# Residual scaling on GpSimd and a second DMA add in the down projection of a two-layer trunk

### What does this kernel compute?

```
  h = x @ w_in   (one combined input projection, columns split among head groups)
  head group A: chunked gMLP spatial gating;  head group B: sliding-window (128) GQA with rotary and sinks
  x = LayerNorm(alpha * x + concat(A, B) @ w_out)
  x = LayerNorm(alpha * x + ConvFFN(x))   ConvFFN: up-proj (2 x 2816) -> causal conv (w=3) -> gelu(g)*u -> down
```

```
    y = jnp.einsum('btf,fd->btd', jax.nn.gelu(g, approximate=False) * u, w_down)
    x = layer_norm(DEEPNORM_ALPHA * x + y, ln2_g, ln2_b)
```

### What does the change do?

The gain and bias of the first LayerNorm are scaled by `ALPHA` once on ScalarE (`scaled_gains`), and the `residual` multiply (and the bias add of tile 8) goes from VectorE to GpSimd, between its DMA issues. The four `sum_join` additions of VectorE are replaced by a second DMA add `R_U3C`, issued behind `R_U3B`, with a last join (`J_C21`) that waits for it. The `z` rows of the top half are read back three steps earlier, the output rows of the top half are written after all loads of the last steps, and the split of step 2 and the second sample part sit elsewhere in the loops of ScalarE and VectorE. Index constants of the semaphores change with it and are left out below.

```diff
...
-R_P1T, R_U3B, RADDS = 1, 2, 2
+R_P1T, R_U3B, R_U3C, RADDS = 1, 2, 3, 3
 P1_EV = 6
...
                         z_back(l, NB)
-                    elif 9 <= s < 13:
-                        z_back(l, s - 9)
+                    elif 6 <= s < 10:
+                        z_back(l, s - 6)
                     elif 23 <= s < 27:
...
                         down_block(l, s - 4)
-                    if 66 <= s < 76 and s % 2 == 0:
-                        y_rows(l, TOP[(s - 66) // 2])
                     if s == 5:
...
                     pair_in(l + 1, 0)
-                for t in [5] + BY_DVE:
+                for t in TOP + [5] + BY_DVE:
                     y_rows(l, t)
...
+            def residual(l, t):
+
+                rz, q = rzd[t][0:tokens(t), :], tokens(t)
+                if t == NB:
+                    pool.wait_ge(S["gain_ok"], 4 * l + 2)
+                pool.wait_ge(S[zb_of(t)], zb_count(l, t))
+                pool.tensor_tensor(rz, rz, gain[0][0:q, :], ALU.mult).then_inc(S["xp"], 1)
+                if t == NB:
+                    pool.wait_ge(S["xp"], xp_n(l, NB))
+                    pool.tensor_tensor(rz, rz, gain[1][0:q, :], ALU.add).then_inc(S["xp"], 1)
+
...
                     pool.wait_ge(S["joins"], JOINS * l + J_U3 + 4)
-                    out, src = rz_bot[:, :, HT:D], un
+                    out, src = rz_bot[:, :, HT:D] if which == R_U3B else rz_bot[:, :, 0:HT], un
                 pool.dma_start(out, src, accum_op=ALU.add).then_inc(S["radd"], 16)
...
                 act_add(l, KP - 2, 1)
+                residual(l, NB)
                 act_add(l, KP - 2, 2)
                 act_add(l, KP - 1, 0)
+                residual(l, 0)
                 act_add(l, KP - 1, 1)
+                residual(l, 1)
                 weight_add(l, T_1, 0)
+                residual(l, 2)
                 act_add(l, KP - 1, 2)
+                residual(l, 3)
                 weight_add(l, T_1, 1)
...
                     weight_add(l, T_2, g)
+                    residual(l, 4 + g)
                 weight_add(l, T_3, 0)
+                residual(l, 7)
                 weight_add(l, T_3, 1)
...
                 residual_add(l, R_U3B)
+                residual_add(l, R_U3C)
                 if l < DEPTH - 1:
...
                 if l and t in (0, 4):
-                    act.wait_ge(S["radd"], 16 * (RADDS * (l - 1) + (R_U3B if t else R_P1T)))
+                    act.wait_ge(S["radd"], 16 * (RADDS * (l - 1) + (R_U3C if t else R_P1T)))
                 src = x_bank(l, t).rearrange("p b (k t) -> p b k t", t=P)[:, :, :, 0:tokens(t)]
...
+            def scaled_gains(l):
+
+                act.wait_ge(S["gain_landed"], 64 * l + 32)
+                for n in range(2):
+                    act.activation(gain[n][:], gain[n][:], ACT.Copy, scale=ALPHA).then_inc(S["gain_ok"], 1)
+                act.activation(identr[:], ident[:], ACT.Copy).then_inc(S["gain_ok"], 1)
+
             def row_hi(l):
-                act.activation(identr[:], ident[:], ACT.Copy).then_inc(S["gain_ok"], 1)
                 act.wait_ge(S["p1_ev"], P1_EV * l + 5)
-                act.activation(dbh[:], gain[1][:, HT:D], ACT.Copy, scale=ALPHA).then_inc(S["gain_ok"], 1)
+                act.activation(dbh[:], gain[1][:, HT:D], ACT.Copy).then_inc(S["gain_ok"], 1)
...
                     else:
-                        for s in range(3):
+                        for s in range(2):
                             down_hi(l, s)
...
                 for s in range(NST):
-                    if 3 <= s + 2 < NST:
+                    if s + 2 < NST:
                         down_hi(l, s + 2)
                         act_hi(l, s + 2)
-                    if s == 1:
+                    if s == 0:
                         gelu(l, FT - 1)
+                    elif s == 1:
+                        sample_hi(l, 1)
                     elif s == 3:
-                        sample_hi(l, 1)
-                    elif s == 4:
                         negated(l, KP - 1, 1)
                     elif s == 6:
+                        scaled_gains(l)
                         sample_hi(l, 2)
...
-            def residual(l, t):
-
-                rz, q = rzd[t][0:tokens(t), :], tokens(t)
-                dve.wait_ge(S["gain_landed"], 64 * l + 32)
-                dve.wait_ge(S[zb_of(t)], zb_count(l, t))
-                dve.scalar_tensor_tensor(out=rz, in0=rz, scalar=ALPHA, in1=gain[0][0:q, :], op0=ALU.mult, op1=ALU.mult).then_inc(S["xp"], 1)
-                if t == NB:
-                    dve.wait_ge(S["xp"], xp_n(l, NB))
-                    dve.scalar_tensor_tensor(out=rz, in0=gain[1][0:q, :], scalar=ALPHA, in1=rz, op0=ALU.mult, op1=ALU.add).then_inc(S["xp"], 1)
-
...
                 dve.wait_ge(S["d_tile"], 4 * (l * NP + P_1) + i + 1)
-                dve.scalar_tensor_tensor(out=p1[:, i, :], in0=gain[1][:, 0:HT], scalar=ALPHA, in1=ps[:, PX[i], :], op0=ALU.mult, op1=ALU.add)\
-                    .then_inc(S["p1_ev"], 1)
+                dve.tensor_tensor(p1[:, i, :], ps[:, PX[i], :], gain[1][:, 0:HT], ALU.add).then_inc(S["p1_ev"], 1)
...
-                dve.wait_ge(S["gain_ok"], 2 * (l + 1))
-                dve.scalar_tensor_tensor(out=dbl[:], in0=gain[1][:, HT:D], scalar=ALPHA, in1=dbh[:].bitcast(F32), op0=ALU.mult, op1=ALU.subtract)\
-                    .then_inc(S["p1_ev"], 1)
+                dve.wait_ge(S["gain_ok"], 4 * (l + 1))
+                dve.tensor_tensor(dbl[:], gain[1][:, HT:D], dbh[:].bitcast(F32), ALU.subtract).then_inc(S["p1_ev"], 1)
...
                 dve.wait_ge(S["d_tile"], 4 * (l * NP + p) + i + 1)
-                if j == J_VB:
+                if j in (J_C11, J_VT, J_P6):
+                    dve.wait_ge(S["joins"], JOINS * l + {J_C11: J_P1, J_VT: J_P3, J_P6: J_VT}[j] + i + 1)
+                elif j == J_VB:
                     dve.wait_ge(S["xp"], xp_n(l, t) + 1)
-                elif j == J_P3:
-                    dve.wait_ge(S["radd"], 16 * (RADDS * l + R_P1T))
-                else:
-                    dve.wait_ge(S["joins"], JOINS * l + {J_C11: J_P1, J_VT: J_P3, J_P6: J_VT, J_C21: J_H0}[j] + i + 1)
+                else:
+                    dve.wait_ge(S["radd"], 16 * (RADDS * l + {J_P3: R_P1T, J_C21: R_U3C}[j]))
                 rz = half_of(t, half)
...
-
-            def sum_join(l, i):
-
-                dve.wait_ge(S["joins"], JOINS * l + J_U3 + i + 1)
-                dve.wait_ge(S["xp"], xp_n(l, 4 + i) + 1)
-                rz = half_of(4 + i, 0)
-                dve.tensor_tensor(rz, rz, un[:, i, :], ALU.add).then_inc(S["joins"], 1)
...
                     if last:
-                        for s in range(1, 3):
-                            down_lo(l, s)
-                            act_lo(l, s)
+                        down_lo(l, 1)
+                        act_lo(l, 1)
                     if f:
...
                 for s in range(NST):
-                    if 3 <= s + 2 < NST:
+                    if s + 2 < NST:
                         down_lo(l, s + 2)
...
                         conv_up(l, FT - 1)
+                        sample_lo(l, 1)
                     elif s == 2:
...
                         rows_copy(l, FT - 1)
-                    elif s == 3:
-                        sample_lo(l, 1)
                     elif s == 6:
...
                         sample_lo(l, 3)
-                    elif s == 9:
-                        residual(l, NB)
                     elif s == 10:
...
                         row_step(l)
-                    elif 13 <= s < 17:
-                        residual(l, s - 13)
-                    elif 17 <= s < 21:
-                        first_join(l, s - 17)
+                    elif 16 <= s < 20:
+                        first_join(l, s - 16)
                         if s == 18:
...
                         stats(l, TOP[s - 24], 0)
-                    elif 29 <= s < 32:
-                        residual(l, s - 25)
                     elif s == 32:
                         sample_part(l, 2, 1, P_SAMP[P_3])
-                    elif s == 36:
-                        residual(l, 7)
                     elif s in (33, 34):
...
                             third(l, i)
-                    elif s in (67, 69, 74, 75):
-                        sum_join(l, (67, 69, 74, 75).index(s))
                     elif s in (71, 73):
...
                             stats(l, 4 + s - 71 + i, 1)
```

More of the change, by code:

```diff
@@ L65 @@
 P_SAMP = {P_1: PY[3], P_2: PX[0], P_3: PY[0], P_5: PX[0]}
-J_S1, J_P1, J_S2, J_C11, J_S3, J_P3, J_S5, J_VT, J_VB, J_P6, J_U2, J_U3, J_H0, J_C21, JOINS = 0, 4, 8, 10, 14, 16, 20, 22, 26, 30, 34, 38, 42, 46, 50
+J_S1, J_P1, J_S2, J_C11, J_S3, J_P3, J_S5, J_VT, J_VB, J_P6, J_U2, J_U3, J_C21, JOINS = 0, 4, 8, 10, 14, 16, 20, 22, 26, 30, 34, 38, 42, 46
 DORD = [0, 1, 2, 3, 8, 4, 5, 6, 7]
```

### What did one profiled run look like?

One profiled execution on the slowest core, in us unless ns is written; L12 is line 12 of the kernel. 1 busy time (PEld: TensorE's weight loads), 2 busy tenths in 40 slices (PEclk: granted clock), 3 DMA queues, 4 the chain that ended last, 5 costly groups with the idle time before them and its releaser, 6 DMA issues.

```text
span 2258.9 us, 35379 instructions
## 1 busy us (share of the span) xinstructions
PE 2142.2 (95%) x13884; PEld 1930.6 (85%) x13884; DVE 1591.7 (70%) x2112; ACT 1041.1 (46%) x1859; POOL 811.1 (36%) x516
## 2 busy tenths in 40 slices
PE   7999999899999999899999999989999999999995
PEld 7997677899999998788788866779999999977884
DVE  1477767877777777666736687577777777767575
ACT  3226755544443444345522277564434434444552
POOL 1115245645545542101221242446455455400101
PEclk9999999999999999999999999999999999999998
DMA  5303166145555548987761212642554554599965
GB/s 159 87 20 82 36 195 181 60 125 143 128 131 136 137 129 262 274 246 185 182 165 48 53 46 87 181 154 69 135 142 120 139 145 119 131 327 265 227 159 158
DMA packets 253951, 325.83 MB, mean 144 GB/s; under 512 B 39889, under 2 KB 158417, under 8 KB 253713
## 3 DMA queue, kind: packets, MB, share of 16 engines
q1 hardware_dynamic: 223288, 261.70, 36.7%
q0 software_dynamic: 30496, 61.87, 16.8%
HBM read 217.65 MB, written 98.03 MB: 140 GB/s over the span
## 4 chain that ended last, share of the span: by engine, by line
PE 68%; DVE 14%; DMA 6%; ACT 5%; issue 3%; POOL 2%; SPq 0%; ACTq 0%; DVEq 0%; POOLq 0%
PE ps L2684 35%; PE ps L2364 10%; PE ps L2776 9%; PE ps L2623 5%; DMA rz_top<-gain 2%; PE ps L2427 1%; PE ps L2800 1%; PE ps L2507 1%; DMA rz_bot<-un 1%; DMA araw<-f_scr 1%; DVE al L1954 1%; DVE bnst L1643 1%; DVE dl L1950 1%; POOL bl L973 1%; PE ps L2522 1%
## 5 line engine op out<-in xcount | busy, mean ns | idle before, releaser
L2684 PE MATMUL ps<-bt,bh 128*128 128x272 f32 (+1 forms) x3520 | 593.3, 290 | 16.3 <-DVE bt L1859 7.7
L2684 PEld LDWEIGHTS ps<-bt,bh 128*128 128x128 f32 x3520 | 504.8, 190 | 18.0 <-issue 8.3
L1260 ACT ACTIVATE bh<-wblk 128x512 fp32r<-128x512 f32 x308 | 183.0, 623 | 491.1 <-POOL wblk L985 290.9
L2684 PE MATMUL ps<-bt,bl 128*128 128x272 f32 (+1 forms) x1760 | 369.9, 290 | 0.0
L2684 PEld LDWEIGHTS ps<-bt,bl 128*128 128x128 f32 x1760 | 279.6, 191 | 0.0
L2776 PE MATMUL ps<-dh,ah 128*128 128x512 f32 x616 | 245.1, 398 | 25.4 <-DVE al L1954 16.2
L973 POOL TENSOR_TENSOR bl<-wblk,bh 128x512 fp32r<-128x512 f32 x98 | 160.9, 1644 | 294.8 <-ACT bh L1260 294.8
L1877 DVE TENSOR_TENSOR bl<-wblk,bh 128x512 fp32r<-128x512 f32 x210 | 162.3, 806 | 140.1 <-ACT bh L1260 140.1
L2776 PE MATMUL ps<-dh,al 128*128 128x512 f32 x616 | 242.0, 393 | 0.0
L2776 PE MATMUL ps<-dl,ah 128*128 128x512 f32 x616 | 241.9, 393 | 0.0
L2684 PE MATMUL ps<-ba,bh 128*128 128x272 f32 (+2 forms) x1408 | 236.5, 290 | 4.1 <-DVE gu L1900 2.4
(11 more groups left out here) (268 smaller groups left out, 4231.4 us busy)
## 6 DMA issues: line engine op xcount, KB each, us to landing
wblk<-in_w_up SPq DMA_DIRECT2D x88, 512.0 KB, 6.1
a_scr<-hg SPq DMA_DIRECT2D x44, 552.0 KB, 3.6
e_scr<-hg POOLq DMA_DIRECT2D x44, 512.0 KB, 5.9
araw<-a_scr SPq DMA_DIRECT2D x66, 256.0 KB, 6.0
w<-in_w_down SPq DMA_DIRECT2D x66, 256.0 KB, 7.8
araw<-e_scr SPq DMA_DIRECT2D x66, 256.0 KB, 5.2
w<-in_w_down POOLq DMA_DIRECT2D x16, 1024.0 KB, 10.0
wrow<-in_w_out SPq DMA_DIRECT2D x48, 256.0 KB, 5.2
```

What stands on the lines that cost most here:

```text
L1260: act.activation(bh[b][:], block_of(f, b), ACT.Copy).then_inc(S["u_hi"], 1)
L2684: e = nc.tensor.matmul(up_half(f, b, n), lhs, rhs[:, c:HW_] if n else rhs[:, 0:c], start=(k == 0 and m == 0), stop=(k == HK - 1 and m == 2))
```

### How long did it take before?

| | before |
|---|---|
| time, median of 3 runs | 2260.64 us (2260.14 to 2265.76) |
| the profiled execution | time 2260.64 us, span 2258.9 us |
| busy: TensorE, VectorE, ScalarE, GpSimd | 95%, 70%, 46%, 36% |
| granted TensorE clock, mean | 0.986 |
| down projection of layer 0, 925 to 1118 us | TensorE 191.15 of 193.00, VectorE 131.10, GpSimd 21.19 |
| its start, 860 to 925 us | TensorE 57.87 of 65.00, DMA share 1.00, 306 GB/s |
| end of the last layer, 2218 to 2259 us | TensorE 17.83 of 41.00, VectorE 23.20 |

### Did it help?

The edit cost 0.91% of the run time.

| | before | after |
|---|---|---|
| time, median of 4 runs each | 2263.2 us (2260.14 to 2268.3) | 2284.41 us (2282.83 to 2285.26) |
| ratio after to before | | 1.0091, 95% interval 1.0068 to 1.0113 |
| profiled execution: time, span | 2260.64, 2258.9 us | 2284.06, 2282.3 us |
| busy: TensorE, VectorE, GpSimd | 2142.2, 1591.7, 811.1 us | 2153.5, 1606.6, 860.4 us |
| mean granted TensorE clock | 0.986 | 0.98 |

The change makes the kernel 0.9% slower (the four runs before are the three above and one of 2268.3 us). The 23.4 us between the two spans are found by cutting each trace, one profiled execution of each kernel, at the same instructions: the first split of a layer's down projection, the first product on VectorE (`first_out`), the first gain add. A split is the VectorE subtraction that makes an operand's low part, `dl` of a weight and `al` of an activation.

What follows compares the result with a forecast made beforehand. The prediction took TensorE to bound the down-projection, idle only at the start and at the end, where DMA adds and VectorE come last. Its terms, -5 + 3 + 0.5, gave about -1.5 us: 2259 us, between 2251 and 2267.

Steps and rivals of the forecast that it cites:

- The start: Start of the down projection: tile 8's multiplies leaving VectorE cut TensorE's sample-sum wait by 2.4 us per layer, about -5 us.
- The reordered start: Before the last ConvFFN work: one step of weight splits taken out, counted within the 2.4 us per layer.
- The other residuals and the sum joins: On VectorE, besides tile 8's residual: they sit in VectorE slack, so moving them is worth nothing.
- The end: End of the last layer: a second DMA add behind the first makes a new link, +3 us.
- second add: Last layer's end: as long as the first, 12.24 us, ending near 2243.1, 4.5 us later than the first join.
- an earlier start of the first add: Last layer's end: without output rows between the gain adds, the first add may start about 2 us sooner.
- The strongest way to slower: Last layer: top-half output rows stretch both adds by half, +12 us, start gives nothing, 2271 us; chance of slower 0.16.
- The boundary of the layers: The second add in layer 0, where TensorE has next-layer matmuls to do meanwhile: +0.5 us.

### Why was the prediction wrong?

The prediction was about 1.5 us faster, 2259 us, between 2251 and 2267; measured were 2284.41 us against 2263.2, ratio 1.0091 (1.0068 to 1.0113).

**Main cause.** The residual multiplies on GpSimd cost the time. With them put back on VectorE and the rest of the change left in place the kernel took 2265.57 us, ratio 1.0005 (0.9988 to 1.0021) to the kernel before; with them alone moved to GpSimd in the kernel before it took 2274.78 us, ratio 1.0049. Of the 22.7 us that the change took longer in the two down projections than the kernel with the residuals back on VectorE, 12.7 are waits of TensorE and 10.0 the same matmuls at a lower granted clock (0.92 in both starts, for 1.00 and 0.97).

The multiplies do harm in two ways, which runs with dead work on GpSimd in their places, whose result nobody reads, took apart in part. Cut each down projection at its first finished product into a start and a rest. Memsets as long as the multiplies, which read nothing, held no VectorE split (the subtraction that makes the low part of a weight, `dl`, or of an activation, `al`; the longest took 0.694 us), yet cost 7.7 us: the rests grew by 15.0 us and the starts shrank by 7.4. GpSimd's DMA adds go out late there, among the loads, one of which took 15.6 us. The change cost another 15.0 us (22.7 less 7.7), and its multiplies, which read, hold VectorE's splits, one `al` of 0.68 us for 7.37 us. The starts grow with the time that splits are held in them: 101.4 us with memsets (none held), 105.3 with dead multiplies (12.3 us held), 108.1 with longer ones (15.0), 115.9 in the changed kernel with tile 8 back on VectorE (21.5), 121.6 in the changed kernel (24.3). These are lengths of one profiled execution each; the times of memsets, dead multiplies and longer dead multiplies, 2274.84, 2273.88 and 2278.15 us, do not tell the three apart (ratios 1.0055 and 1.0056 to the kernel before).

**The start, forecast -5 us for two layers, was +16.3 us.** The step that failed is that the two instructions of tile 8 (a multiply and a bias add), taken off VectorE ahead of the sample sums, take 2.4 us off TensorE's wait for these sums in each layer. The wait was 3.5 us for 4.0 in layer 0, and waits for splits came in. VectorE was not freed: the same work took 2.39 and 2.87 us on GpSimd (1.21 and 1.22 on VectorE before), and VectorE's splits, with two inputs in SBUF, stood still while it ran. The multiplies also wait for ScalarE's gains, so that they begin at 907.66 us, into the splits that the sample sums need. The `al` held for 7.37 us used up the two steps that the splits run ahead; TensorE idled 4.14 us, its next step ran with matmuls of 0.63 us for 0.40 (the lower of the two levels, 1.2 GHz: the granted clock was 0.50 from 918.0 to 921.5 us and 0.84 in the mean from 905 to 938 us), and a later `dl` met the next pair of multiplies, 4.56 us. The Trainium skill ("SBUF — State Buffer", section "Who interferes with whom") states that a VectorE instruction with two SBUF inputs contends with a GpSimd instruction that reads SBUF and not with one that only writes it; the traces agree on both, 7.37 us behind multiplies and at most 0.694 us beside memsets.

**The reordered start**, one step of splits taken out from before the last ConvFFN work, was counted as part of the gain. It gave none: with the residuals on VectorE the starts took 53.56 and 55.17 us, for 52.46 and 52.91 before. In the kernel before, VectorE also stood there 5.92 us for a sample part, whose load took 7.97 us, so that a few microseconds more or less in front of it could be hidden. This slack may be why moving the residuals alone cost 3.1 and 4.0 us in the starts, with splits held for 24.5 us there, while the whole change cost 8.6 and 7.7 with 24.3 us held, and so why the parts do not add up; no run isolated it.

**"The other residuals and the sum joins are worth nothing"** failed for the residuals: behind the first finished product the projections took 1.6 and 4.2 us longer than before, 9.8 us longer in all than with the residuals back on VectorE. VectorE did have slack there: with the splits held for 20 us (the change) and for 22 to 25 (dead multiplies) these stretches were no longer than with memsets, which hold none. GpSimd's queue did not, as its DMA adds come between the multiplies.

**The end, forecast +3 us in the last layer, was -1.4 us** from the first gain add to the end (68.68 to 67.25 us); with the residuals alone on GpSimd, and the end as before, it was 67.5 us, so that there is no cost to explain. (The +3 was a second add ending 4.5 us behind the first join, less 2 us for an earlier start of the first add, which is 2.5.) The mis-sized term is the second add: sized by the first one's 12.24 us it took 7.6 us, and since it was issued when the first one let TensorE go on, it ran under the last matmuls (2255.66 to 2262.02) and ended ahead of the first join at 2262.05. The first add began 3.4 us earlier behind the first gain add (forecast 2) and took 13.56 us beside the output rows. The strongest way to slower that was named, output rows that stretch both adds by half, did not come about. Its price of 2271 us was also short by its own terms: 12 us on the forecast of 2259 keep the 5 us that the start was to win, and without them it is 2276.

**The boundary of the layers, forecast +0.5 us, was +2.6** (first gain add to the next layer's plain input matmuls: 83.99 and 86.55 us); but 86.72 us were measured with the boundary's code unchanged, so nothing is put down to the change.

What stays open: dead multiplies that read for about as long as the real ones cost 13.7 us over the same kernel without them, 9.0 us less than the real ones. In the trace the dead ones held the splits in pieces of 2.23, 1.60 and 3.96 us and let each pass, 15.0 us in the two starts for 24.3; with tile 8's two instructions back on VectorE, the longest hold was 3.86 us and the starts were 3.7 and 2.0 us shorter, though the time, 2284.49 us, was not. That long holds cost more than several short ones, or only that more is held in all, fits both; neither isolates it. No run scaled the gains earlier, so that what the multiplies cost at another place in the start is not known.

### What carries over to other kernels?

Work moved from VectorE to GpSimd need not be off VectorE's path: here splits with two inputs in SBUF stood still while GpSimd multiplied out of SBUF. Before moving such work, look at what VectorE must run beside it and how many steps its output runs ahead of TensorE; here holds cost time in the starts, where the lead was used up, and none that can be seen in the rests. Compute in a queue that also issues DMAs had a second price here, as the DMAs behind it moved into another stretch: 7.7 us with memsets alone. Size a serial DMA add by what else moves at that time and not by its neighbour of the same size: 7.6 us for a forecast of 12.24.

### What did the runs show of the hardware?

- A VectorE instruction can be held through more than one GpSimd instruction: the `al` that began at 910.66 us ended at 918.03, after a bias add, two DMA issues and a multiply on GpSimd (910.13 to 917.48), though no multiply is on record from 913.00 to 914.30 (spans on GpSimd are rough in the profile). The DMA issues alone did not hold: with memsets for the multiplies a `dl` at 919.11 us took 0.69 us beside the same two issues (918.10 to 919.67 us the second).
- Small instructions are held as well: 0.21 us of sample split became 2.19 us.
- A DMA add of 1024 KB took 12.24 and 13.56 us beside loads and output rows, and 7.6 us beside the last of the output rows (1.93 MB moved in all from 2253 to 2262 us, 0.88 of it not in GpSimd's queue).
- GpSimd's multiply of 128 by 1024 took 2.67 to 3.39 us in the start and just behind it, VectorE's 1.22 us.
